# Moving work in time: transposes inside a unit, key units before forget units, and the last outputs before the turns

**Profile.** One profiled execution on the slowest core, in us unless ns is written; L12 is line 12 of the kernel. 1 busy time (PEld: TensorE's weight loads), 2 busy tenths in 40 slices (PEclk: granted clock), 3 DMA queues, 4 the chain that ended last, 5 costly groups with the idle time before them and its releaser, 6 DMA issues.

```text
span 768.7 us, 12938 instructions; the slowest of 8 cores (758.5 to 768.7 us)
## 1 busy us (share of the span) xinstructions
PE 732.2 (95%) x5136; PEld 658.1 (86%) x5136; DVE 422.4 (55%) x834; ACT 329.6 (43%) x629; POOL 105.8 (14%) x159
## 2 busy tenths in 40 slices
PE   5988988998999999999999999999999999999998
PEld 3766768887798797989889898787999999999998
DVE  4547464464637273554727467667457666654351
ACT  4733642433243343443434243444356555643330
POOL 0002121321222221222222122100100000000000
PEclk9999998999899999999999999999999999999999
DMA  8956711606030302003020035901336656656650
GB/s 248 283 155 215 231 65 49 184 1 192 0 111 0 110 2 82 29 1 110 1 84 1 0 118 181 344 5 55 111 121 200 194 173 182 202 167 192 211 186 15
DMA packets 34812, 92.44 MB, mean 120 GB/s; under 512 B 3296, under 2 KB 19552, under 8 KB 29760
## 3 DMA queue, kind: packets, MB, share of 16 engines
q1 hardware_dynamic: 34752, 91.61, 38.1%
HBM read 83.59 MB, written 8.01 MB: 119 GB/s over the span
## 4 chain that ended last, share of the span: by engine, by line
PE 79%; DVE 2%; issue 1%; DMA 1%; ACT 1%; POOL 0%; DVEq 0%; ACTq 0%; POOLq 0%
PE p_psP L289 24%; PE m_psZ L1916 13%; PE m_psW L1916 13%; PE p_psP L1094 11%; PE p_psO L1018 2%; PE p_psW L1006 2%; PE p_psZ L994 2%; PE p_psS L970 2%; PE m_psA L1571 1%; DMA scratch_b<-p_ob 1%; PE m_psO L1599 1%; PE p_psT L958 1%; PE p_psK L982 1%; PE m_psW L1586 1%; PE m_psZ L1528 1%
## 5 line engine op out<-in xcount | busy, mean ns | idle before, releaser
L289 PE MATMUL p_psP<-p_whi,p_xhi 128*128 128x512 f32 x320 | 129.7, 405 | 0.0
L289 PE MATMUL p_psP<-p_whi,p_xlo 128*128 128x512 f32 x320 | 126.9, 397 | 0.0
L289 PE MATMUL p_psP<-p_wlo,p_xhi 128*128 128x512 f32 x320 | 126.5, 395 | 0.0
L92 ACT ACTIVATE r_whi<-r_wst 128x1024 fp32r<-128x1024 f32 x72 | 73.8, 1048 | 47.5 <-DMA r_wst<-in_w_ff 47.5
L1094 PE MATMUL p_psP<-p_xhi,p_whi 128*128 128x256 f32 (+1 forms) x288 | 86.2, 299 | 4.2 <-DVE p_ob L783 4.2
L99 DVE TENSOR_TENSOR r_wlo<-r_wst,r_whi 128x1024 fp32r<-128x1024 f32 x72 | 85.9, 1218 | 0.0
L1094 PE MATMUL p_psP<-p_xhi,p_wlo 128*128 128x256 f32 (+1 forms) x288 | 83.9, 291 | 0.0
L1094 PE MATMUL p_psP<-p_xlo,p_whi 128*128 128x256 f32 (+1 forms) x288 | 83.4, 290 | 0.0
L289 PEld LDWEIGHTS p_psP<-p_whi,p_xlo 128*128 128x128 f32 x320 | 60.5, 189 | 14.3
L289 PEld LDWEIGHTS p_psP<-p_whi,p_xhi 128*128 128x128 f32 x320 | 60.7, 190 | 13.8 <-issue 1.2
L289 PEld LDWEIGHTS p_psP<-p_wlo,p_xhi 128*128 128x128 f32 x320 | 60.9, 190 | 12.9
(11 more groups left out here) (310 smaller groups left out, 1764.8 us busy)
## 6 DMA issues: line engine op xcount, KB each, us to landing
r_wst<-in_w_ff SPq DMA_DIRECT2D x36, 1024.0 KB, 5.9
p_wst<-in_w_in SPq DMA_DIRECT2D x32, 512.0 KB, 9.6
p_nat<-in_np SPq DMA_DIRECT2D x14, 512.0 KB, 3.6
p_xst<-in_xp SPq DMA_DIRECT2D x14, 512.0 KB, 6.2
e_bias<-in_bias SPq DMA_DIRECT2D x2, 1280.0 KB, 10.6
scratch_b<-p_ob SPq DMA_DIRECT2D x6, 256.0 KB, 2.4
e_kvB<-scratch_b SPq DMA_DIRECT2D x1, 1536.0 KB, 7.3
p_xst<-in_x SPq DMA_DIRECT2D x4, 288.0 KB, 8.7
```

What stands on the lines that cost most here:

```text
L92: self.nc.scalar.activation(self.whi[z][:, e, :, :], self.wst[z][:, e, :, :], ACT.Copy).then_inc(self.whi_ready, 1)
L289: return nc.tensor.matmul(bank(n)[0:rows(units[n]), :], lhs, rhs, start=start, stop=stop)
```

**Old kernel.**

| | before |
|---|---|
| time, median of 2 runs | 768.46 us (768.24 to 768.68) |
| profiled execution, its own time | 770.47 us |
| span of its slowest core (core 2) | 768.7 us; all cores 758.5 to 768.7 us |
| TensorE matmuls busy | 732.2 us (95%) |
| VectorE busy | 422.4 us (55%) |
| ScalarE busy | 329.6 us (43%) |
| GpSimd busy | 105.8 us (14%) |
| mean granted TensorE clock, core 2 | 0.987 |
| HBM traffic | 119 GB/s over the span |

**Computes.**

```python
# one layer: x -> RMSNorm -> one projection, split among three head groups
(qa, ka, va), (qb, kb, vb), (q_c, k_c, v_c, log_f), gc = project(rmsnorm(x, g), w_in, ...)
# A, stick-breaking attention: a running product over all earlier keys
log_1m = where(mask, -softplus(z), 0.0)
w = where(mask, exp(log_sigmoid(z) + (cumsum(log_1m, reverse=True) - log_1m)), 0.0)
oa = w @ v
# B, softmax attention over the own chunk and the 8 before it, with a relative bias
ob = softmax(s + rel_bias) @ vb
# C, gated linear recurrence (HGRN2)
G = cumsum(log_f)
o = (causal q k decay) @ v + (q * exp(G)) @ S
S_new = exp(G_last) * S + (k * exp(G_last - G)).T @ v
oc = rmsnorm(o) * silu(gc)
# output projection, residual, squared-ReLU MLP, residual
h = x + concat(oa, ob, oc) @ w_o
y = h + (relu(rmsnorm(h) @ w_up) ** 2) @ w_down
```

**Change tried.** Five parts. (1) `units`: the two key units of block 2 (GK, 2) go ahead of the forget units of block 1; the tables of turns follow, with the scores of block 0 one turn closer at the end, those of block 2 two turns earlier, and the splits of the frames of block 3 one unit earlier counted from the load, which is issued two units later. (2) `turn_heads`: the transposes of normed queries and keys always come after the first half of a unit, also where the other small work goes ahead of it. (3) On VectorE `forget` goes ahead of the scans of the running products. (4) In `mix` on ScalarE, the copy to `Ax` goes ahead of `take_turned` in turn 8, and the last sum of squares ahead of the second `take_high`; on VectorE the second split of the ring goes behind an evacuation. (5) On TensorE `outputs(2)` goes ahead of `join.turn(1)` and of the waits before it.

```diff
--- before.py
+++ after.py
@@ -112,10 +112,11 @@
     units = [(GG, 0, t) for t in range(3)] + [(GC, 0, e) for e in range(H)] + [(GQ, 0, t) for t in (2, 0, 1)]
     units += [(GV, 0, t) for t in (0, 2, 1)] + [(GB, 0, t) for t in (0, 2, 1)] + [(GK, 0, t) for t in (2, 0, 1)]
     units += [(GF, 0, e) for e in range(H)]
-    units += [(GB, 1, 0), (GB, 1, 1), (GK, 1, 0), (GK, 1, 1), (GB, 2, 0), (GB, 2, 1)]
-    units += [(GF, 1, e) for e in range(H)] + [(GV, 1, 0), (GV, 1, 1)]
-    for b in range(2, NB):
-        units += [(GK, b, 0), (GK, b, 1)] + [(GF, b, e) for e in range(H)] + [(GV, b, 0), (GV, b, 1)]
+    units += [(GB, 1, 0), (GB, 1, 1), (GK, 1, 0), (GK, 1, 1), (GB, 2, 0), (GB, 2, 1), (GK, 2, 0), (GK, 2, 1)]
+    for b in range(1, NB):
+        if b > 2:
+            units += [(GK, b, 0), (GK, b, 1)]
+        units += [(GF, b, e) for e in range(H)] + [(GV, b, 0), (GV, b, 1)]
     NU = len(units)
     at = {u: n for n, u in enumerate(units)}
     rows = lambda u: NEW if u[1] == 0 and u[2] == 2 and u[0] not in (GC, GF) else P
@@ -146,8 +147,11 @@
 
     a_pairs = [(b, q, g) for b in range(NB) for q in range(2) for g in range(H // 2)]
     a_turn = {}
+    a_first = [at[GK, 0, 1] + 3]
+    for b in range(1, NB):
+        a_first.append(max(at[GK, b, 1] + 3, a_first[-1] + 8))
     for i, (b, q, g) in enumerate(a_pairs):
-        a_turn[at[GK, b, 1] + 3 + (2 if b < NB - 1 else 1) * (q * H // 2 + g)] = i
+        a_turn[a_first[b] + {0: (0, 2, 4, 5), NB - 1: (0, 1, 2, 3)}.get(b, (0, 2, 4, 6))[i % H]] = i
     NA = len(a_pairs)
     NAV = NA // 2
 
@@ -171,7 +175,7 @@
     for b in range(1, NB):
         t0 = START if b == 1 else last_of_block[b - 2] + 1
         for d, step in ((0, "square0"), (1, "square1"), (1, "norm"), (2, "diag"), (3, "spread"),
-                        (2 if b <= 2 else 5, "split0"), (3 if b <= 2 else 6, "split1")):
+                        ({1: 2, 2: 2, 3: 4}.get(b, 5), "split0"), ({1: 3, 2: 3, 3: 5}.get(b, 6), "split1")):
             prep.setdefault(t0 + d, []).append((b, step))
     prep.setdefault(HEAD, []).append((0, "spread"))
     x_load = {(START if b == 1 else last_of_block[b - 2] + 1): b for b in range(1, NB)}
@@ -881,6 +885,8 @@
                 s = slice(t * P, (t + 1) * P)
                 nc.vector.tensor_tensor(qlo[:, :, s], psT[:, :, :], qhi[:, :, s].bitcast(F32), ALU.subtract
                                         ).then_inc(qlo_ready, 1)
+            if u - 2 in f_of:
+                forget(u - 2)
             i = a_turn.get(u - 1)
             if i is not None:
                 b, q, g = a_pairs[i]
@@ -901,8 +907,6 @@
                 last.then_inc(scanned, 1)
                 dve.wait_ge(scanned, i + 1)
                 nc.vector.tensor_copy(carry[:, m:m + 2].unsqueeze(2), cp[:, :, 0:1]).then_inc(carried, 1)
-            if u - 2 in f_of:
-                forget(u - 2)
             for n in job_turn.get(u, []):
                 kind, t, _ = jobs[n]
                 if kind == "q":
@@ -945,7 +949,7 @@
             last = nc.tensor.matmul(flat, z[:, 0:P], z[:, :], start=True, stop=False, skip_group_check=True)
         last.then_inc(zeroed, 1)
 
-        def beside(u):
+        def turn_heads(u):
 
             n = u - 2
             if n in t_of:
@@ -957,6 +961,9 @@
                 for h in range(H):
                     last = nc.tensor.transpose(psT[:, h, :], khl[k % 2][:, h, :, :], ident[:, :])
                 last.then_inc(turned, 1)
+
+        def beside(u):
+
             for b, step in prep.get(u, []):
                 if step == "spread":
                     spread_norm(b)
@@ -1070,6 +1077,7 @@
         head()
         for u in range(HEAD, TURNS):
             if u >= NU:
+                turn_heads(u)
                 beside(u)
             else:
                 g, b, t = units[u]
@@ -1084,6 +1092,8 @@
                 for kk in range(KD):
                     if fresh and kk % 4 == 0:
                         pe.wait_ge(xlo_ready, x_parts(b, kk // 4))
+                    if kk == 4:
+                        turn_heads(u)
                     if kk == 4 and not early:
                         beside(u)
                     if first and kk % 2 == 0:
@@ -1341,20 +1351,21 @@
                              ).then_inc(u_ready, 1)
         for turn in range(1, NUNIT):
             weights(turn)
+            if turn == LEVELS - 1:
+                act.wait_ge(a_ready, through(LEVELS - 1))
+                nc.scalar.activation(Ax[:, :, :], psA[0][:, :, :], ACT.Copy).then_inc(crossed, 1)
             take_turned(turn - 1)
             if turn in (3, 4):
                 ring.split_act(act, 2 * (turn - 3))
                 ring.split_act(act, 2 * (turn - 3) + 1)
             if turn == LEVELS - 1:
-                act.wait_ge(a_ready, through(LEVELS - 1))
-                nc.scalar.activation(Ax[:, :, :], psA[0][:, :, :], ACT.Copy).then_inc(crossed, 1)
                 sum_squares(0)
             if turn == LEVELS:
                 sum_squares(1)
         act.wait_ge(av_done, 2)
         join.take_high(act, 0)
+        sum_squares(2)
         join.take_high(act, 1)
-        sum_squares(2)
         take_turned(NUNIT - 1)
 
     @block.vector
@@ -1500,8 +1511,8 @@
                 ring.split_dve(dve, 0)
             if turn == 9:
                 gate(0)
-                ring.split_dve(dve, 1)
         evacuate(1, 0, 2)
+        ring.split_dve(dve, 1)
         gate(1)
         join.take_low(dve, 0)
         join.take_low(dve, 1)
@@ -1647,12 +1658,12 @@
             values(turn - 2)
             turn_weights(turn - 1)
 
+        outputs(2)
         pe.wait_ge(nmax_ready, NUNIT - 1)
         after(pe, "act")
         pe.wait_ge(o_out, 3)
         pe.wait_ge(ring.consts, 32)
         join.turn(1)
-        outputs(2)
         values(NUNIT - 2)
         turn_weights(NUNIT - 1)
         pe.wait_ge(ring.wlo_ready, 2)
```

**Forecast.** TensorE was taken to bound the kernel, busy 732.2 of 768.7 us. Gains of 7.5 + 2 + 0.5 + 1 + 2.5 = 13.5 us, less 1.5 us coming back, gave 756.5 us, range 750 to 764.

**After the run.** New time over old: 0.9846, so faster.

| | before | after |
|---|---|---|
| device time, median | 769.18 us (8 runs) | 757.28 us (9 runs) |
| ratio to before, 95% interval | | 0.9846 (0.9832 to 0.986) |
| span of the slowest core in the profiled execution | 768.7 us | 756.2 us |
| spans of all cores | 758.5 to 768.7 us | 749.1 to 756.2 us |
| mean granted TensorE clock, by core | 0.984 to 0.991 | 0.991 to 1.000 |

The change makes the kernel 11.9 us faster, 1.5%. In one run of the changed kernel (833.1 us) the four cores of one die ran at a mean clock of 0.81 to 0.83, and it isn't in the ratio.

A forecast was written before the change was run, and what follows sets the result against it.

The forecast's parts named there:

- The term of the stall: Before the past value units: two long key units placed there win back 7.5 of 8.6 us of idle time and low clock.
- The forgets ahead of the running products: On VectorE: decayed keys released sooner, up to 1.9 us on psK; 1 us counted, as the product chain starts later.
- The strong case against the forecast: Past forget turns: scans held back some 2 us in each of 28, TensorE waits in a third; about 775 us, no chance given.
- What comes back: Third block: 1.5 us lost again as waits, from scores two turns earlier and frames split right before use.
- The turns to the last stage: There TensorE idles 1.6 us and loses 1.7 us to low clock; last outputs fill the wait, 2.5 us counted.
- The transposes: Query and key transposes: waits of 3.5 and 2.5 us go only partly, as the unit awaits its bank; 2 us counted.
- The term for the clock: From 112 to 126 us: the low clock of 0.76 stays in part, 0.5 us gained back.

**Why the prediction was right, and where its terms were not.**

The time forecast was 756.5 us in a range of 750 to 764, the measured one 757.28. The whole is right and so are the three places of the gain; one term failed, two were too small, and the loss was put in the wrong block.

**The main cause.** The kernel got faster because TensorE stood still less at three places, and ran less at half clock behind them. The largest is the stall before the past value units. With the order of the units changed alone, the kernel took 762.8 us (ratio 0.9902), and the work from the first unit of block 1 to the first forget unit of block 2 took 79.9 us on every core instead of 85.8 us as a mean. The stall began with a DMA: SyncE issued a scratch store of band keys behind a weight load of 2 MB, and ScalarE waited for it, 7.4 us on core 2 and 4.9 to 8.9 us on the eight cores, as it needed that buffer for a forget unit. Behind ScalarE stood the weight splits, VectorE's evacuation and TensorE. With nothing but the stores issued ahead of the loads, no core's ScalarE waited for that store, and this work took 82.7 us. So the order of the DMAs accounts for 3.1 of the 5.9 us. The change leaves the store where it was, and it still takes 10.1 us to land. But two long key units, which were due anyway, now follow the band-key units, and the store's buffer goes to the second of them and not to a forget unit: on core 2 VectorE writes it at 184.4 us, 2.9 us after the store has landed. The Trainium skill (DMA: Bandwidth & Descriptors, "Queues, rings and completion order") says that descriptors are consumed in ring order on each DMA engine. The traces agree: before the change the store landed 9.8 us after its issue and 0.7 us after the last piece of the load ahead of it, where the median of such stores is 2.4 us, and issued ahead of the load it took 2.0 us.

**The term of the stall** was 7.5 us for core 2. The order alone gave 7.3 us on that core (87.2 to 79.9 us), so its size was right for the order; the mean of the cores is 5.9 us, as core 2 had the second longest stall of the eight cores. The whole change gives 5.5 us there. One detail of its reasoning was off: it had the two key units stand between the store and the forget unit that needs its buffer, while in the new order that buffer goes to a key unit.

**The forgets ahead of the running products** were counted as 1 us gained, and here the step failed. They gain nothing: the wait on psK (TensorE ahead of the transposes of the decayed keys) that they were to shorten was 1.9 us before, is 1.4 us in the changed kernel and 1.5 us both with the forgets put back and with the order of the units alone. The profile names no releaser for that wait, so nothing had shown that the forgets ended it. They cost 1.4 us: with them put back, the same stretch took 80.3 us on all cores instead of 81.7, as VectorE made the forget's products and scan first, GpSimd got the running product later, and TensorE waited 1.3 us to turn it. It happens once, ahead of the first past value unit. The strong case against the forecast, that this would strike a third of the 28 past forget turns and make the kernel slower, was the right mechanism at the wrong size: from the first forget unit of block 2 to the end of the projection, nothing moved (265.9 and 265.8 us as means).

**What comes back** was counted as 1.5 us, as waits in the third block. What came back is 1.8 us, in the second block: the 1.4 us of the forgets and 0.4 us that are left to the transposes at mid-unit. The earlier scores and the later splits of the third and fourth block cost nothing that the traces show.

**The turns to the last stage** were mis-sized: 2.5 us were counted, 4.1 us were gained on core 2 (57.9 to 53.8 us) and 4.6 us as a mean. The forecast took 1.6 us of waiting and 1.7 us of low clock and then held a part back, for no reason that the rows gave; it left out the wait of 0.8 us for the copy that one of the moved pieces removes. The three together are the 4.1 us of core 2. The last outputs moved alone brought the stretch to 54.8 us on all cores, all parts together to 53.9.

**The transposes** were counted as 2.5 us, 0.5 of them for the clock; measured from the first full query unit to block 1 were 2.1 us as a mean in the changed kernel and 1.6 us with them alone, where the time of the kernel didn't change by an amount that can be measured (ratio 0.9988, 0.9963 to 1.0012). The reasoning, that most of the wait moves from the transposes to the unit itself, is what the trace shows: 3.5 us became 2.1 us and 2.5 us became 1.9 us. The term for the clock was too small on that core: around the transposes it went from 0.76 to 1.00, and core 2 gained 4.4 us there. On cores 0, 5 and 6 of the changed kernel the clock still falls at this place (0.89 from 112 to 128 us), and they are its slowest.

So that the sum came so near is in part luck. As means of the cores, the forgets missed by 2.4 us and the stall by 1.6; the last stage's surplus of 2.1 us and the 1.1 us that were taken off too much for what comes back paid for most of it. On core 2, from which all terms were read, the span fell by 15.0 us and not by 12: 5.5 us where the key units moved, 4.4 with the transposes, 4.1 at the turns to the last stage, and 1.1 ahead of the first full query unit, for which no term stood. The device time goes by the slowest core, and in the changed kernel that is another one, with 756.2 us against 753.7.

**What to carry to other kernels.**

Where an engine waits for a DMA, look at what the issuing queue sent just before it, and ask which buffer the waiting engine wanted: either the store goes ahead of the load, or work that is due anyway and wants the buffer later goes between. Work that releases something early on a shared engine holds back whatever stood behind it: before moving it ahead, check which of the two TensorE waits for last, stretch by stretch. Price a wait on TensorE with the clock behind it, core by core: the same wait costs some cores much more than others.

**What the runs showed of the hardware.**

**The same wait has several prices.** Before the change, every core had waits of 1.5 and 0.8 us at the turns to the last stage, but the stretch took 56.3 us on one core, 57.9 us on some and 59.5 us on others; without the waits it took 53.9 us on all. The windows from 525 to 545 us, on core 5 and then on core 1 of the kernel before, have the same busy time and not the same clock:

```profile
525.00:545.00 20.00, 17.65 (x143) 15.48 (x143) 10.91 (x26) 8.80 (x40) 4.23 (x7) 1.00 0.29 100
```

```profile
525.00:545.00 20.00, 17.65 (x116) 15.19 (x114) 11.32 (x25) 7.51 (x35) 2.39 (x4) 0.83 0.15 54
```

Core 5 did 143 matmuls in these 20 us, core 1 only 116, with the same idle time of 2.35 us. Part of the difference is other work, since core 5 begins the output projection at 541.8 us. Over the same 117 matmuls up to that point core 5 took 16.8 us and core 1 20.0. So 2.4 us of waits cost 2.4 us where the clock stayed, and up to 5.6 us where it fell to its lower level of 1.2 GHz. The Trainium skill (TensorE: Matmul & The Clock Gate, "Part 1: The HAM clock gate") says that the clock gate's default state is the lower of two levels, 1.2 and 2.4 GHz, and that activity releases the higher one. The trace agrees with the ratio of the levels: on core 2 of the kernel before, the same pairs of matmuls start 0.42 us apart in the low piece and 0.23 us apart behind it:

```profile
541.39 0.63 PE L1629 MATMUL m_psA<-e_v,m_Ax 128*128 128x128 f32 x2
541.81 0.64 PE L1630 MATMUL m_psA<-e_state,e_rqp 128*128 128x128 f32 x2
...
544.46 0.39 PE L1629 MATMUL m_psA<-e_v,m_Ax 128*128 128x128 f32 x2
544.69 0.39 PE L1630 MATMUL m_psA<-e_state,e_rqp 128*128 128x128 f32 x2
```

**Busy time hides the low clock.** Both cores above are "busy" for 17.65 us. Only the granted clock and how far the same work got tell them apart.

**A small store behind a large load lands with the load.** A store of 256 KB took 9.8 us when it was issued behind four loads of 512 KB on the same queue, and 2.0 us when it was issued ahead of them.
